# Feed-forward gate and up computed turned: wide products of high weights, narrow products of low weights

## What was changed

The weights of gate and up become the stationary operand, in slabs of 128 gate and 128 up columns with all eight blocks of the contraction. High and low activations stand side by side, so that one product of 512 columns multiplies the high weights with both; a product of 256 columns multiplies the low weights with the high activations. A slab takes 16 of each. The result has features on the partitions, so the transposes go. ScalarE copies the half with the low activations out of PSUM, VectorE adds the other half, multiplies the gate with a row of the tokens' roots (spread over the partitions once), and multiplies SiLU's result with up; the root of the up half is applied to the output when it is added to x. TensorE waits for the high part of a slab (`hi_ready`) before the wide products and for the low part (`split_ready`) before the narrow ones.

```diff
-        inH = sb("inH", [P, KD, T], F32R)
-        at_inL = nc.sbuf_base
-        inL = sb("inL", [P, KD, T], F32R)
+        in_parts = sb("in_parts", [P, KD, 2, T], F32R)
+        at_inL = at_inH + SLAB * 4
+        inH, inL = (in_parts[:, :, i, :] for i in range(2))
         src_in = (inH, inL)
         ident = sb("ident", [P, P])
...
+
+        def both_parts(pe, slot, bank, c, k, stop=False):
+
+            return pe.matmul(psum[:, bank + c, :], weights_of(slot, KD)[0][:, k, c * P:(c + 1) * P],
+                             in_parts[:, k, :, :].rearrange("p a t -> p (a t)"), start=(k == 0), stop=stop)
+
+        def low_weights(pe, slot, bank, c, k, stop=False):
+
+            return pe.matmul(psum[:, bank + c, 0:T], weights_of(slot, KD)[1][:, k, c * P:(c + 1) * P], inH[:, k, :],
+                             start=False, stop=stop, skip_group_check=True)
...
-            mid_norm = RawNorm(src_in, 1, NT, range(4, 8))
+            mid_norm = RawNorm(src_in, 1, NT, range(4, 8), spreads=True)
...
-            N_PAIRS = N_FFN_IN // 2
-            gate_of = lambda p, t: gate[:, 2 * (p % 2) + t, :]
-            hidden_of = lambda p, t: hidden[:, 2 * (p % 2) + t, :]
-            in_bank = lambda p, t: pair_bank(s_in + 2 * p, t)
-            turn_bank = lambda p: psum[:, 2 if p == N_PAIRS - 1 else 6 + p % 2, :]
+            summed = lambda j: gate[:, 2 * (j % 2):2 * (j % 2) + 2, :]
+            gate_of = lambda j: gate[:, 2 * (j % 2), :]
+            up_of = lambda j: gate[:, 2 * (j % 2) + 1, :]
+            hidden_of = lambda j: hidden[:, j % 2, :]
+            root_row = hidden[:, 2, :]
+            ROOT_BANK = 6
+            in_bank = lambda j: 2 * ((s_in // 2 + j) % 2)
             own_root = lambda t: rstd[:, NT + t:NT + t + 1]
+            act_at, dve_at = {}, {}
+            for j in range(N_FFN_IN + 2):
+                for name, back in (("low", 0), ("silu", 1), ("high", 2)):
+                    if 0 <= j - back < N_FFN_IN:
+                        act_at[name, j - back] = len(act_at) + 1
+                for name, back in (("rooted", 0), ("product", 1)):
+                    if 0 <= j - back < N_FFN_IN:
+                        dve_at[name, j - back] = len(dve_at) + 1
...
-                def tile_of_slab(s, t):
-                    w = weights_of(s % RING, KD // 2)
-                    for i in range(KD // 2):
-                        k = KD // 2 * (s % 2) + i
-                        if s < s_in + 2:
-                            mid_norm.wait_lo(pe, k)
-                        mm = three(pe, psum[:, pair_bank(s, t), :], [v[:, k, t * P:(t + 1) * P] for v in src_in],
-                                   [v[:, i, :] for v in w], k == 0, k == KD - 1)
-                    return mm
-
-                def turn_hidden(p):
-                    pe.wait_ge(bank_read, ff_banks + NT * (p + 1))
-                    if p >= 2:
-                        pe.wait_ge(hidden_ready, p - 1)
-                    for j in range(2):
-                        for t in range(NT):
-                            mm = pe.transpose(turn_bank(p)[:, j * T + t * P:j * T + (t + 1) * P],
-                                              hidden_of(p, t)[:, j * P:(j + 1) * P], ident[:, :])
-                    mm.then_inc(hidden_turned, 1)
-
-                for s in range(s_in, s_in + N_FFN_IN):
-                    p = (s - s_in) // 2
-                    pe.wait_ge(split_ready, s + 1)
-                    for t in range(NT):
-                        if s % 2 == 0:
-                            pe.wait_ge(bank_read, ff_banks + s - s_in - BANKS + t + 1)
-                        mm = tile_of_slab(s, t)
-                        if t == 0 and s == s_in:
-                            pe.wait_ge(x_added, 4)
-                            for pair in (2, 3):
-                                mid_norm.turn(pe, pair)
-                        elif t == 0 and s % 2 == 1 and p > 0:
-                            turn_hidden(p - 1)
-                    mm.then_inc(slab_used, 1)
+                def hidden_slab(j, ks):
+                    slot, bank, done = (s_in + j) % RING, in_bank(j), ks[-1] == KD - 1
+                    pe.wait_ge(hi_ready, s_in + j + 1)
+                    if ks[0] == 0:
+                        pe.wait_ge(bank_read, ff_banks - 2 + 2 * j if j < 2 else ff_banks + j - 1)
+                    for c in range(2):
+                        for k in ks:
+                            if j == 0 and c == 0:
+                                mid_norm.wait_lo(pe, k)
+                            both_parts(pe, slot, bank, c, k, stop=(k == KD - 1))
+                    pe.wait_ge(split_ready, s_in + j + 1)
+                    for c in range(2):
+                        for k in ks:
+                            mm = low_weights(pe, slot, bank, c, k, stop=(k == KD - 1))
+                    if done:
+                        mm.then_inc(slab_used, 1)
+
+                first_ks, last_ks = range(KD // 2), range(KD // 2, KD)
+                hidden_slab(0, first_ks)
+                pe.wait_ge(x_added, 4)
+                for pair in (2, 3):
+                    mid_norm.turn(pe, pair)
+                hidden_slab(1, first_ks)
+                hidden_slab(0, last_ks)
+                hidden_slab(1, last_ks)
+                mid_norm.spread(pe, all_ones[:, :], mem_diag, ROOT_BANK)
+                for j in range(2, N_FFN_IN):
+                    hidden_slab(j, range(KD))
 
                 for i in range(N_FFN_OUT):
                     s = s_out + i
                     pe.wait_ge(split_ready, s + 1)
-                    pe.wait_ge(hidden_ready, i + 1)
+                    pe.wait_ge(hidden_ready, 2 * i + 2)
                     w = weights_of(s % RING, 2)
-                    if i == 2:
-                        turn_hidden(N_PAIRS - 1)
...
-                def silu(p):
-                    act.wait_ge(slab_used, s_in + 2 * p + 2)
-                    if p == 0:
-                        act.wait_ge(rstd_ready, mid_norm.root)
-                    for t in range(NT):
-                        act.activation(gate_of(p, t), psum[:, in_bank(p, t), 0:T], ACT.Silu, scale=own_root(t))\
-                           .then_inc(silu_ready, 1)
-
-                def hidden_hi(p):
-                    act.wait_ge(hidden_turned, p + 1)
-                    act.activation(flat(act_H, p), turn_bank(p), ACT.Copy).then_inc(silu_ready, 1)
+                def low_copy(j):
+                    act.wait_ge(slab_used, s_in + j + 1)
+                    if j >= 2:
+                        act.wait_ge(hidden_step, dve_at["product", j - 2])
+                    act.activation(summed(j), psum[:, in_bank(j):in_bank(j) + 2, T:2 * T], ACT.Copy).then_inc(gate_rounded, 1)
+
+                def silu(j):
+                    act.wait_ge(hidden_step, dve_at["rooted", j])
+                    act.activation(gate_of(j), gate_of(j), ACT.Silu).then_inc(gate_rounded, 1)
+
+                def hidden_hi(j):
+                    act.wait_ge(hidden_step, dve_at["product", j])
+                    act.activation(act_H[:, j, :], hidden_of(j), ACT.Copy).then_inc(gate_rounded, 1)
 
                 act.preload_act_table_set(SILU_SET)
+                low_copy(0)
                 split_hi(act, s_in + 2)
-                for p in range(1, N_PAIRS):
-                    split_hi(act, s_in + 2 * p + 1)
-                    silu(p - 1)
-                    split_hi(act, s_in + 2 * p + 2)
-                    hidden_hi(p - 1)
+                for j in range(1, N_FFN_IN - 1):
+                    split_hi(act, s_in + j + 2)
+                    low_copy(j)
+                    if j >= 1:
+                        silu(j - 1)
+                    if j >= 2:
+                        hidden_hi(j - 2)
                 for i in range(N_FFN_OUT):
                     split_hi(act, s_out + i + 1)
                     if i == 0:
-                        silu(N_PAIRS - 1)
-                    elif i == 2:
-                        hidden_hi(N_PAIRS - 1)
+                        low_copy(N_FFN_IN - 1)
+                    if i <= 1:
+                        silu(N_FFN_IN - 2 + i)
+                    if i <= 2:
+                        hidden_hi(N_FFN_IN - 3 + i)
...
-                def hidden_nat(p):
-                    for t in range(NT):
-                        dve.wait_ge(silu_ready, 3 * p + t + 1)
-                        dve.scalar_tensor_tensor(out=hidden_of(p, t), in0=psum[:, in_bank(p, t), T:2 * T],
-                                                 scalar=own_root(t), in1=gate_of(p, t), op0=ALU.mult,
-                                                 op1=ALU.mult).then_inc(bank_read, 1)
-
-                def hidden_lo(p):
-                    dve.wait_ge(silu_ready, 3 * p + 3)
-                    dve.tensor_tensor(flat(act_L, p), turn_bank(p), flat(act_H, p).bitcast(F32),
+                def add_parts(j):
+                    dve.wait_ge(gate_rounded, act_at["low", j])
```

(56 more changed lines are left out.)

## What the kernel has to compute

```python
def rms_norm(x, gain):
    x32 = x.astype(jnp.float32)
    y = x32 * lax.rsqrt(jnp.mean(x32 * x32, axis=-1, keepdims=True) + EPS) * gain.astype(jnp.float32)
    return y.astype(x.dtype)
...
        x = x + mixed @ w_o[layer]

        h2 = rms_norm(x, norm2_gain[layer])
        gate, up = split_cols(h2 @ w_ffn_in[layer], (FF_HIDDEN, FF_HIDDEN))
        x = x + (jax.nn.silu(gate) * up) @ w_ffn_out[layer]
    return x
```

## Baseline

| what | value |
|---|---|
| time, median of 3 runs | 751.66 us (751.66 to 752.29) |
| profiled execution | 748.74 us, span 746.9 us on its slowest core |
| mean granted TensorE clock of that core | 0.926; 1.00 from 281 to 524 us |
| TensorE busy, 340 to 440 us | 20.00 of every 20.00 us |
| TensorE busy, 440 to 460 us | 19.73 of 20.00 us |
| VectorE busy, 360 to 460 us, per 20 us | 11.22, 10.39, 10.60, 9.99, 10.30 us |
| ScalarE busy, 360 to 460 us, per 20 us | 7.67, 9.90, 8.42, 9.98, 7.75 us |
| memory traffic of the core, 335 to 460 us | 258 GB/s |
| loads of the ring on the chain of waits, 412 to 456 us | 7.41, 8.25, 6.46 and 8.31 us |
| products before and after the turns of a pair (line 1552) | start at 364.82 and 365.41 us |
| first output product (line 167, `wH` and `act_H`) | starts at 460.0 us |
| ScalarE copy 128x512 from PSUM (line 1638) | median 598 ns |
| VectorE 128x512, one input in PSUM (line 1700) | median 683 ns |
| VectorE 128x256, one input in PSUM (line 1694) | mean 475 ns |

### One profiled run, no edit

One profiled execution on the slowest core, in us unless ns is written; L12 is line 12 of the kernel. 1 busy time (PEld: TensorE's weight loads), 2 busy tenths in 40 slices (PEclk: granted clock), 3 DMA queues, 4 the chain that ended last, 5 costly groups with the idle time before them and its releaser, 6 DMA issues.

```text
span 746.9 us, 10876 instructions; the slowest of 8 cores (742.2 to 746.9 us)
## 1 busy us (share of the span) xinstructions
PE 655.1 (88%) x4670; PEld 543.3 (73%) x4670; DVE 448.7 (60%) x612; ACT 315.3 (42%) x375; POOL 83.0 (11%) x116
## 2 busy tenths in 40 slices
PE   7999999999999999999999999999999988043333
PEld 7998878889999999988888887887989764000001
DVE  3675787877678858755554555455667222874443
ACT  4455567334646666355445444533546220010000
POOL 1400006002000000000000000103130001542310
PEclk9999999999999999999999999999999999555555
DMA  8545546432333345447776876567977993899995
GB/s 254 199 176 182 207 169 224 171 113 87 125 128 113 114 143 196 170 175 254 236 273 237 287 265 234 197 243 258 309 229 252 322 343 143 261 341 342 342 337 183
DMA packets 24767, 164.99 MB, mean 221 GB/s; under 512 B 3213, under 2 KB 3765, under 8 KB 5648
## 3 DMA queue, kind: packets, MB, share of 16 engines
q1 hardware_dynamic: 18960, 128.05, 49.3%
q0 software_dynamic: 5744, 36.25, 14.6%
q10 hardware_dynamic: 16, 0.01, 0.0%
HBM read 164.16 MB, written 0.14 MB: 220 GB/s over the span
## 4 chain that ended last, share of the span: by engine, by line
PE 62%; DMA 17%; DVE 12%; ACT 5%; issue 2%; SPq 0%; POOL 0%; ACTq 0%; DVEq 0%
PE psum L167 16%; PE psum L169 16%; PE psum L168 16%; DMA ring<-in_w_stream 8%; DMA own_ring<-in_experts,expert 7%; DVE wL L163 5%; ACT wH L155 4%; DMA own_late_l<-in_experts,last_half 3%; PE psum L1185 2%; PE psum L980 1%; DVE own_ring L2528 1%; PE psum L994 1%; PE psum L2399 1%; PE psum L970 1%; DVE CUM L744 1%
## 5 line engine op out<-in xcount | busy, mean ns | idle before, releaser
L163 DVE TENSOR_TENSOR wL<-ring,wH 128x2048 fp32r<-128x2048 f32 x86 | 197.0, 2291 | 151.4 <-ACT wH L155 151.1
L155 ACT ACTIVATE wH<-ring 128x2048 fp32r<-128x2048 f32 x85 | 162.7, 1915 | 184.4 <-PE psum L169 116.2
L167 PE MATMUL psum<-wH,inH 128*128 128x512 f32 (+1 forms) x384 | 146.9, 382 | 0.3 <-DVE wL L163 0.2
L169 PE MATMUL psum<-wH,inL 128*128 128x512 f32 (+1 forms) x384 | 144.6, 377 | 0.0
L168 PE MATMUL psum<-wL,inH 128*128 128x512 f32 (+1 forms) x384 | 144.4, 376 | 0.0
L167 PE MATMUL psum<-inH,wH 128*128 128x256 f32 x360 | 103.2, 287 | 0.3 <-DVE wL L163 0.2
L168 PE MATMUL psum<-inL,wH 128*128 128x256 f32 x360 | 101.8, 283 | 0.0
L169 PE MATMUL psum<-inH,wL 128*128 128x256 f32 x360 | 101.7, 283 | 0.0
L167 PEld LDWEIGHTS psum<-wH,inH 128*128 128x128 f32 x384 | 72.3, 188 | 16.0 <-DVE wL L163 2.7
L169 PEld LDWEIGHTS psum<-wH,inL 128*128 128x128 f32 x384 | 72.3, 188 | 13.5
L168 PEld LDWEIGHTS psum<-wL,inH 128*128 128x128 f32 x384 | 72.4, 188 | 12.4
(11 more groups left out here) (499 smaller groups left out, 986.2 us busy)
## 6 DMA issues: line engine op xcount, KB each, us to landing
ring<-in_w_stream SPq DMA_DIRECT2D x86, 1024.0 KB, 6.2
own_ring<-in_w_own SPq DMA_DIRECT2D x12, 1024.0 KB, 11.0
ring<-in_w_own SPq DMA_DIRECT2D x4, 1024.0 KB, 15.1
own_beside<-in_w_own SPq DMA_DIRECT2D x3, 1024.0 KB, 9.2
own_late_h<-in_w_own SPq DMA_DIRECT2D x3, 1024.0 KB, 11.1
w<-in_cmp_w POOLq DMA_DIRECT2D x2, 1024.0 KB, 13.6
x<-in_w_own SPq DMA_DIRECT2D x2, 1024.0 KB, 13.0
own_at_w<-in_w_own SPq DMA_DIRECT2D x2, 1024.0 KB, 8.9
```

Source lines behind the costliest of these rows:

```text
L155: act.activation(wH[:, slot, :], ring[:, slot, :], ACT.Copy).then_inc(hi_ready, 1)
L163: dve.tensor_tensor(wL[:, slot, :], ring[:, slot, :], wH[:, slot, :].bitcast(F32), ALU.subtract).then_inc(split_ready, 1)
L167: pe.matmul(out_, lhs[0], rhs[0], start=start, stop=False)
L169: return pe.matmul(out_, lhs[1], rhs[0], start=False, stop=stop)
```

## Timing with the edit

The kernel now needs 1.0% more time.

The changed kernel takes 1.0102 times as long as the kernel before, 95% interval [1.0069, 1.0135]: 761.88 us against 752.2 us, medians of 6 runs each. Measured once more beside two of the experiments, the ratio was 1.0099 [1.0071, 1.0127]. It is slower by about 1%.

A forecast was written before the change was run, and what follows sets the result against it. The weight ring was to bound gate and up: 12.4 us per pair against TensorE's 11.1, 13 us over ten pairs less 3 us of slack, net about +10 us on 752.2 us. Forecast 762 us, range 753 to 771.

The forecast's parts named there:

- the round of the weight ring: Gate and up: a buffer's load, high copy, low difference and next load would lengthen to load + 6.1 us, setting the end.
- TensorE wins about 2 us: Gate and up: slab products go from 5.4 to 5.5 us, turns of 0.4 us per pair go; 22 slabs win 2 us.
- What the round gains: Ring round: copy 0.6, sum 0.7, root product 0.4 us, handovers 0.2 add 1.9 to load + 4.2 us.
- The mean load: Ring loads in gate and up: median 6.8 us before; slower pacing should bring the mean near 6.3 us.
- The slack of 3 us: Gate and up: 3 us come off the 13 us over ten pairs, as high and low parts may come slightly late.
- The other side: Ring loads: spaced loads fall to 5 us each, TensorE stays fed, lost turns show as 749.5 us; faster had chance 0.12.

## Looking back

### Why the prediction was right, and which of its terms were not

**The main cause is the round of the weight ring.** A buffer is loaded, ScalarE makes its high part (the high copy), VectorE takes its low part (the low difference), and only then is it loaded again. The change put three steps of the slab before (ScalarE's copy out of PSUM, VectorE's sum, the product with the root) between the high copy and the low difference. That made the round the load and 5.94 us, 11.88 us for two slabs, where TensorE needs 11.12. With the copy issued ahead of the high copy and nothing else changed, the round is the load and 4.29 us and the loss is gone: 1.0003 of the kernel before, where the changed kernel has 1.0099. With the kernel before left as it was and 1.4 us of additions put into its round, the time is 1.0116 of it.

**The banks are how the late loads reach TensorE, not a cause of their own.** Most of TensorE's pauses between slabs in the changed kernel are waits for the sum that frees its PSUM banks. But that sum follows the copy out of PSUM, which follows the high copy, and the high copy waited for the load 20 times, 54.9 us in total, and hardly ever for TensorE. The chain of waits runs load, high copy, copy, sum, root product, low difference, load, and leaves TensorE's products out. Moving the copy ahead of the high copy frees the banks earlier as well, so that run doesn't separate the two; the kernel before with additions in its round does, since it lost the same without any wait for a bank.

**TensorE wins about 2 us: right, but the sum left it out.** The prediction gave TensorE about 2 us, from a slab of 5.4 us that becomes 5.5 us and from turns of 0.4 us per pair that go. Measured, a pair took 11.37 us in the kernel before and takes 11.12 us without a wait in the changed one. Ten pairs win 2.5 us, and 0.4 us of that goes on the products that spread the roots, so 2.1 us are left. Both terms were set a little low: a slab takes 5.56 us, and a pair's turns cost 0.49 us (11.37 less 48 products of 0.2267 us). The slip is in the last step: the prediction held ring rounds of 12.4 us against 11.1 us and said that the 2 us are in the 11.1 already. That difference is what is lost against the changed kernel's own products. Against the kernel before, the 2 us had to come off: 8 us by its own terms, not 10.

**What the round gains: right.** The prediction added 1.9 us for copy, sum and root product with their handovers to 4.2 us, and made it the load plus 6.1 us; the chain of waits shows the load plus 5.94 us, 0.59 + 0.70 + 0.42 us of work and the gaps between them.

**The mean load: mis-sized.** It was set at 6.3 us and measured 5.93 on core 2. The start was the median 6.8 us of one core, the slowest. The eight cores of the kernel before have medians from 5.1 to 6.9 us, 6.0 in the mean, and on core 2 the chain of waits in this stage ran through TensorE alone. In the changed kernel they are 5.4 to 6.1 us, 5.8 in the mean, and on four of the eight cores the median rose. That slower pacing shortens the loads, as the prediction assumed, is not shown. With 5.93 us the round is 11.88 us and not 12.4, so ten rounds exceed TensorE's 111.2 us by 7.6 us and not by 13.

**The slack of 3 us: wrong.** The prediction took 3 us off, as high and low parts may come a little late: a slab starts on its high part and needs the low part only 3.65 us later, after its wide products. That lateness is only lent. The first output product needs the low part at once, and there TensorE stood still for 2.9 us. It even lost the start that it had: its third slab began 1.8 us before the first of the ten rounds (348.71 and 350.51 us), and both ended at 469.31 us. So the term is 1.8 us more and not 3 us less.

**The sum, redone on core 2.** 7.6 us of rounds and 1.8 us of lost start are 9.4 us of waiting; less the 2.1 us that TensorE wins, that is 7.3 us, and the stage grew from 125.6 to 133.0 us. The prediction had 13 - 3 = 10 us. Its mechanism was right; that 10 us came so near the measured 7.7 us is in part luck, since a round set too long was partly offset by a slack that did not exist, and a gain left out by a cost left out, the one in the next paragraph.

**One cost was not in the sum.** After the 2.9 us of idle time at the end of the stage, the first output products of core 2 ran at half clock. Windows of core 2 of the changed kernel, granted clock third from the right:

```profile
466.40:469.30 2.90, 0.00 (x0) 0.00 (x0) 2.75 (x4) 1.08 (x1) 0.00 (x0) 0.91 0.37 150
469.30:472.10 2.80, 2.79 (x7) 2.21 (x8) 1.93 (x5) 1.93 (x4) 0.00 (x0) 0.50 0.59 158
472.10:475.00 2.90, 2.90 (x14) 2.36 (x13) 2.68 (x3) 0.00 (x0) 0.00 (x0) 0.99 0.58 232
```

Six products took 2.7 us instead of 1.4, so 1.3 us went there. A granted clock of 0.50 is the lower of the two levels, 1.2 GHz. This toll is not peculiar to the changed order: with the copy put first, the slowest core also stood idle for 3.0 us ahead of its first output product, and then ran 3.1 us at 0.50. The wait there is as long as what TensorE wins and more: that core took 127.0 us for the stage, against 126.0 us on the same core of the kernel before. The wait and the half clock after it are enough to take up TensorE's 2 us, as far as one profile shows; it was not tried apart.

**The other side,** 749.5 us if spaced loads fall to 5 us each, did not come. The loads had medians of 5.4 to 6.1 us over the cores; at a round of load + 5.94 us they would have had to reach 5.2 us in the mean, and loads for the second block share the queue with them. As an estimate, the Trainium skill ("DMA: Bandwidth & Descriptors", section "Anatomy of one DMA — SWDGE (gpsimd) path", a fit for loads issued from GpSimd, while these are issued from SyncE) gives 2.0 us and the bytes over 436 GB/s, 4.4 us for 1 MB; the shortest load in these traces took 4.7 us, so the trace agrees that little lies below 5.

**What stays open.** On the chip whose clock was 0.81 to 0.88 in this stage the kernel with the copy put first is at 1.0031 [1.0012, 1.005] of the kernel before, and the one with the low difference ahead of the sum at 1.0022 [1.0006, 1.0038], although TensorE had no idle time from 380 to 460 us on any core of either; no profile of the kernel before was taken there, so whether the wide and narrow products cost more than the old ones at that clock isn't known.

### What to carry to other kernels

Where weights stream through a short ring, write down the round of one buffer, step by step in each engine's own order, and compare the round divided by the number of buffers with the products of a slab; an instruction placed between two of its steps costs its full length as soon as the round is the longer one (two additions put there lengthened the round by 0.92 us). Here the same instructions cost 1% or nothing, depending on whether they stood after the high copy or before it, in the time in which the load was still under way. Look at the loads of all cores, not of the slowest alone, measure both sides against the kernel before, and don't count an allowed lateness as a gain if the next stage asks for it back.

### What the runs showed of the hardware

- TensorE's clock depends on the chip and on its load. On one chip the kernel before was granted 1.00 in this stage on all cores, with TensorE busy 20.00 of 20.00 us. On another, with the copy out of PSUM put first and no idle time from 380 to 460 us on any core, it was granted 0.81 to 0.82 on cores 0 to 3, where a slab took 6.33 us and not 5.56, and 0.87 to 0.88 on cores 4 to 7; these lie between the two levels. There, with half of the narrow products left out and TensorE busy for 65.7 to 69.0 of these 80 us, it was granted 0.92 to 1.00 over the eight cores. Products that were taken away thus came back as clock for the others, and a run on such a chip hides a longer round behind slower products. The Trainium skill ("TensorE: Matmul & The Clock Gate", section "Seeing it yourself") tells of a peak-current limit that takes a die to 13/16 of the clock, 0.81, when three of its cores run dense products. The trace of the second chip agrees with 0.81 on one die; that of the first does not, with all eight cores at 0.92 to 0.93 over the span and 1.00 in this stage.
- Loads of 1 MB differ more from core to core than from kernel to kernel: medians of 5.1 to 6.9 us over the cores before, 5.4 to 6.1 us with the change, and 5.7 to 7.1 us with the copy put first. What sets them was not tried.
- A pause ahead of the output stage was followed by half clock on some cores and not on others. In the changed kernel, core 2 was granted 0.50 for 2.8 us after 2.9 us without a product, and core 4 kept 1.00 after 2.4 us; with the copy put first, core 4 was granted 1.00 for 1.5 us after a pause of 1.9 us, and then 0.51 for 3.5 us.
